# VectorE sums the second modulation group, and part of the convolution moves between the steps of attention

## What was changed

VectorE multiplies each chunk of modulation group 1 by the column of the conditioning vector that belongs to it and adds the products up over the eight contraction blocks, for both vectors. That is 16 passes over 128 x 2048 elements, two chunks ahead of the convolution's input and two ahead of the convolution. The sum goes to a buffer that the late projections have not yet written. What is left, the sum over the partitions, TensorE does after the `va` projection with a stationary operand of zeros and one column of ones, in eight matmuls in place of 32. The ring's slots of these four chunks are released by VectorE. The load loop is written out. Of the 30 looped taps of the convolution 12 stay ahead of attention, and 18 are done three at a time at six places between the steps of attention.

```diff
@@ -23,6 +23,8 @@
 RPB_ROWS, RPB_COLS = 2 * WIN_ROWS - 1, 2 * WIN_COLS - 1
 CONV_W = 31
 PAD = CONV_W // 2
+CONV_GAP = 3
+CONV_FIRST = CONV_W - 6 * CONV_GAP
 NE, TOPK = 32, 4
 SLOTS = 32
 GROUPS = P // SLOTS
@@ -65,6 +67,14 @@
 C_MERGE = _c
 C_OUT = C_MERGE + 3 * len(BRANCHES)
 N_TRUNK = C_OUT + 2
+
+C_SUMMED = C_MOD[1]
+
+
+def used_count(c):
+
+    return c + 1 - (sum(p <= c for p in C_SUMMED) if c < C_PROJ[EARLY] else 0)
+
 
 GATES_AHEAD, GATES_AFTER = [[4], [5], [7], []], [[], [6], [], []]
 MERGES_AHEAD, MERGES_AFTER = [[], [], [], [2, 3]], [[], [], [0, 1], [4, 5, 6, 7]]
@@ -166,6 +176,7 @@
 
         va_tok = zf[:, Z["cg"] * TOK:(Z["cg"] + 4) * TOK].rearrange("p (s c) -> p s c", s=2)
         acc = zblocks("cu")
+        mod_acc = zf[:, Z["qm"] * TOK:Z["qm"] * TOK + 2 * 2048].rearrange("p (s n) -> p s n", s=2)
         branch_out = {"c": zblocks("cu"), "a": zblocks("qa"), "m": zblocks("om")}
 
         rows = carve_all(mf, [("b", [2, TOK], MH), ("g", [2, TOK], MH), ("w", [2, L], MH)])
@@ -186,7 +197,7 @@
         c_out = abias[:, :, :].rearrange("p (h e) k -> p h e k", h=MH)
         sm = carve_all(small, [("amax", [NH, 2]), ("aneg", [NH, 2]), ("asum", [NH, 2]), ("arec", [NH, 2]),
                                ("cols", [10, MH]), ("em", [4, MH]), ("wsrc", [MH, 2]), ("den", [4]),
-                               ("hsum", [8]), ("hvar", [8]), ("mlast", [2], MH), ("eps", [1])])
+                               ("hsum", [8]), ("hvar", [8]), ("mlast", [2], MH), ("eps", [1]), ("pick", [33])])
         eps = sm["eps"]
 
         def sig_gate(u):
...
@@ -346,15 +357,11 @@
             sp.dma_start(kctx[:, :, :], k_ctx_t).then_inc(S["ctx_in"], 16)
             sp.dma_start(vctx[:, :], v_ctx).then_inc(S["ctx_in"], 16)
             sp.dma_start(cinit[:, :, :, :], c_init_t).then_inc(S["ctx_in"], 16)
-            rounds = N_TRUNK // RING
-            with sp.Fori(1, rounds) as r:
-                for s in range(RING):
-
-                    sp.wait_ge(S["chunk_used"], r * RING + (s + 1 - RING))
-                    sp.dma_start(ring[:, slot_of(s), :], trunk_w[bass.ds(r * RING + s, 1)].rearrange(
-                        "o p n -> (o p) n")).then_inc(chunk_in[slot_of(s)], 16)
-            for c in range(rounds * RING, N_TRUNK):
-                sp.wait_ge(S["chunk_used"], c - RING + 1)
+            for c in range(RING, N_TRUNK):
+                if c - RING in C_SUMMED:
+                    sp.wait_ge(S["mods_summed"], C_SUMMED.index(c - RING) + 1)
+                else:
+                    sp.wait_ge(S["chunk_used"], used_count(c - RING))
                 sp.dma_start(ring[:, slot_of(c), :], trunk_w[c]).then_inc(chunk_in[slot_of(c)], 16)
 
             def load_expert(e, i, j):
@@ -487,7 +494,7 @@
 
             def keep_mod(g):
 
-                act.wait_ge(S["chunk_used"], C_MOD[g][-1] + 1)
+                act.wait_ge(S["chunk_used"], C_PROJ[EARLY] if g == 1 else used_count(C_MOD[g][-1]))
                 if g == 2:
                     act.wait_ge(S["mod_turned"], MOD_CHUNKS)
                 func(mod_rows[g], mod_bank[g][:, :], ACT.Copy).then_inc(S["mod_kept"], 1)
@@ -498,7 +505,7 @@
 
 
             def keep_proj(i):
-                act.wait_ge(S["chunk_used"], C_PROJ[i] + 1)
+                act.wait_ge(S["chunk_used"], used_count(C_PROJ[i]))
                 for b in range(4):
                     func(z[:, 4 * i + b, :], bank[2 * (i % 2) + b // 2][:, (b % 2) * TOK:(b % 2 + 1) * TOK],
                          ACT.Identity, bias=pcol("b_in", 4 * i + b)).then_inc(S["proj_kept"], 1)
...
@@ -524,9 +530,9 @@
                 func(rows["w"][:, d, :], negm[:, d, L:TOK], ACT.Exp, bias=minit[:, d:d + 1]
                      ).then_inc(S["w_ready"], 1)
             keep_proj(2)
-            keep_mod(1)
             keep_proj(3)
             keep_proj(4)
+            keep_mod(1)
             keep_mod(2)
 
             act.wait_ge(S["proj_kept"], 4 * EARLY)
@@ -788,6 +794,8 @@
             dve.memset(apad[:, :, :, :], 0.0).then_inc(S["pads_made"], 1)
             dve.memset(vmt[:, :, :, P:P + 1], 1.0).then_inc(S["pads_made"], 1)
             dve.memset(cond, 0.0).then_inc(S["pads_made"], 1)
+            link(dve.memset(sm["pick"], 0.0))
+            dve.memset(sm["pick"][:, 1:2], 1.0)
             dve.wait_ge(S["cond_sig"], 1)
             dve.tensor_tensor(cond[:, :, 0:2], cond[:, :, 0:2],
                               pcol("cond", 0, 2 * KD).rearrange("p (k s) -> p k s", k=KD), ALU.mult
@@ -801,6 +809,27 @@
                                          amask[:, :].unsqueeze(1).to_broadcast([P, 4, L]), ALU.mult, ALU.add
                                          ).then_inc(S["bias_ready"], 1)
 
+            def sum_mods(j):
+
+                c = C_SUMMED[j]
+                arrived(dve, c)
+                w = ring[:, slot_of(c), :].rearrange("p (k n) -> p k n", k=2)
+                if j:
+                    dve.wait_ge(S["mods_summed"], j)
+                for i in range(2):
+                    for s in range(2):
+                        column = cond[:, 2 * j + i, s:s + 1]
+                        if i + j == 0:
+                            ins = dve.tensor_scalar(mod_acc[:, s, :], w[:, i, :], column, None, ALU.mult)
+                        else:
+                            ins = dve.scalar_tensor_tensor(mod_acc[:, s, :], w[:, i, :], column, mod_acc[:, s, :],
+                                                           ALU.mult, ALU.add)
+                    if i == 0:
+                        link(ins)
+                ins.then_inc(S["mods_summed"], 1)
+
+            sum_mods(0)
+            sum_mods(1)
 
             dve.wait_ge(S["cg_sig"], 1)
             dve.wait_ge(S["pads_made"], 1)
@@ -835,6 +864,8 @@
             dve.tensor_scalar(negm, negm, -1.0, None, ALU.mult).then_inc(S["rows_ready"], 1)
             link(dve.tensor_copy(sm["mlast"][:, 0:1], rows["b"][:, 0, L - 1:L]))
             link(dve.tensor_copy(sm["mlast"][:, 1:2], rows["b"][:, 1, 0:1]))
+            sum_mods(2)
+            sum_mods(3)
 
 
             dve.wait_ge(S["glu_done"], 1)
@@ -846,12 +877,17 @@
             for b in range(4):
                 dve.tensor_scalar(accs[b], conv_in(b, 0), pcol("w_dw", b * CONV_W), pcol("b_dw", b),
                                   ALU.mult, ALU.add).then_inc(S["conv_step"], 1)
-            with dve.Fori(1, CONV_W) as w:
-                for b in range(4):
-                    dve.wait_ge(S["conv_step"], w * 4 + (b + 1 - 4))
-                    tap = par[:, bass.ds(w + (PC["w_dw"] + b * CONV_W), 1)]
-                    dve.scalar_tensor_tensor(accs[b], conv_in(b, w), tap, accs[b], ALU.mult, ALU.add
-                                             ).then_inc(S["conv_step"], 1)
+
+            def conv_taps(first, last):
+
+                with dve.Fori(first, last) as w:
+                    for b in range(4):
+                        dve.wait_ge(S["conv_step"], w * 4 + (b + 1 - 4))
+                        tap = par[:, bass.ds(w + (PC["w_dw"] + b * CONV_W), 1)]
+                        dve.scalar_tensor_tensor(accs[b], conv_in(b, w), tap, accs[b], ALU.mult, ALU.add
+                                                 ).then_inc(S["conv_step"], 1)
+
+            conv_taps(1, CONV_FIRST)
 
             def att_scores(i):
 
@@ -890,11 +926,14 @@
             for p in range(NH // 2):
                 att_probs(2 * p)
                 att_probs(2 * p + 1)
+                if p:
+                    conv_taps(CONV_FIRST + (2 * p - 1) * CONV_GAP, CONV_FIRST + 2 * p * CONV_GAP)
                 att_turned(2 * p)
                 att_turned(2 * p + 1)
                 if p < NH // 2 - 1:
                     att_scores(2 * p + 2)
                     att_scores(2 * p + 3)
+                    conv_taps(CONV_FIRST + 2 * p * CONV_GAP, CONV_FIRST + (2 * p + 1) * CONV_GAP)
                 att_out(p)
 
 
...
@@ -1291,8 +1329,9 @@
                 for b in range(4):
                     ins = product(C_PROJ[i], b, h, bank[2 * (i % 2) + b // 2][:, (b % 2) * TOK:(b % 2 + 1) * TOK])
                 ins.then_inc(S["chunk_used"], 1)
-                for c in range(C_PROJ[i] + 1, C_PROJ[i + 1]):
-                    mod_sum(c)
+                for c in C_MOD[2]:
+                    if C_PROJ[i] < c < C_PROJ[i + 1]:
+                        mod_sum(c)
 
             part_sum(0)
             pe.wait_ge(S["consts_made"], 1)
@@ -1309,8 +1348,6 @@
             part_product(1, 2)
             for i in range(2):
                 part_product(i, 3).then_inc(S["chunk_used"], 1)
-            for c in range(C_PROJ[1] + 1, C_PROJ[2]):
-                mod_sum(c)
 
             pe.wait_ge(S["gate_in"], 48)
             for k in range(KD):
@@ -1320,6 +1357,13 @@
             ins.then_inc(S["gates_summed"], 1)
             for i in range(2, EARLY):
                 project(i)
+            pe.wait_ge(S["mods_summed"], MOD_CHUNKS)
+            for s in range(2):
+                for q in range(4):
```

(13 more changed lines are left out.)

## The program it belongs to

```python
sh1, sc1, g1, sh2, sc2, g2 = jnp.split(ctx_cond @ w_mod[l] + b_mod[l], 6, axis=-1)   # ctx_cond = silu(c_ctx)
h = _rmsnorm(xp, norm1_g[l]) * (1 + sc1) + sh1
...
qa, ka, va, cu, cg, qm, km, vm, om, gm, ga, gc, gmx = _split_in(h @ lp['w_in'] + lp['b_in'])
y_a = _neighbourhood_attention(qa, ka, va, k_ctx, v_ctx, lp['rpb'])
y_c = _conformer_conv(cu, cg, lp['w_dw'], lp['b_dw'], lp['cln_g'], lp['cln_b'])
y_m, _ = _mlstm_branch(qm, km, vm, om, gm, lp['mnorm_g'], C0, n0, m0)
mix = _merge(y_a, y_c, y_m, ga, gc, gmx, lp)
xp = xp + g1 * mix
h = _rmsnorm(xp, norm2_g[l]) * (1 + sc2) + sh2
xp = xp + g2 * _moe(h, lp)
```

## The kernel as it stood

| | |
|---|---|
| time, median of 3 | 1298.89 us |
| profiled execution, its time | 1298.23 us |
| profiled execution, its span | 1296.5 us |
| TensorE matmul busy | 1111.7 us (86%) |
| VectorE busy | 359.9 us (28%) |
| ScalarE busy | 234.7 us (18%) |
| DMA, mean over the span | 367 GB/s |
| chain that ended last, by engine | PE 53%, DMA 42%, DVE 2%, ACT 1% |

### One profiled run, no edit

How to read it: one execution, slowest core, us unless ns; L and a number is a source line. 1 busy time by engine, 2 the same in 40 slices (tenths; PEclk the granted TensorE clock), 3 DMA queues, 4 the chain that set the end, 5 groups by cost and what they waited for, 6 DMA issues and landing times.

```text
span 1296.5 us, 25658 instructions
## 1 busy us (share of the span) xinstructions
PE 1111.7 (86%) x10254; PEld 568.4 (44%) x10255; DVE 359.9 (28%) x1067; ACT 234.7 (18%) x500; POOL 6.2 (0%) x24
## 2 busy tenths in 40 slices
PE   6999999999999979977996878776796688979795
PEld 4777887888853423322332323222232232323232
DVE  2189224422332212221221222211121122222122
ACT  2231236311141111110110111100010011111012
POOL 1000000000000000000000000000000000000000
PEclk8999999999999989999998999988898898999897
DMA  9999431433769999999999999999999999999996
GB/s 400 422 375 383 145 130 65 147 134 137 308 251 382 430 427 428 428 428 428 429 428 429 429 429 428 428 429 428 429 429 429 429 428 429 429 429 429 429 427 277
DMA packets 35780, 476.30 MB, mean 367 GB/s; under 512 B 3933, under 2 KB 5341, under 8 KB 6911
## 3 DMA queue, kind: packets, MB, share of 16 engines
q1 hardware_dynamic: 34192, 474.18, 87.3%
q10 hardware_dynamic: 1550, 1.58, 0.4%
HBM read 473.65 MB, written 2.10 MB: 367 GB/s over the span
## 4 chain that ended last, share of the span: by engine, by line
PE 53%; DMA 42%; DVE 2%; ACT 1%; issue 1%; SPq 0%; DVEq 0%
DMA big<-in_w_down 31%; PE low L1218 14%; PE bank L1743 14%; DMA big<-in_w_gu 9%; PE bank L1780 7%; PE low L1447 3%; PE bank L1218 2%; PE low L1233 2%; DMA big<-in_trunk_w 1%; PE bank L1705 1%; PE bank L1669 1%; ACT h L469 1%; PE bank L1250 1%; PE bank L1750 1%; PE bank L1675 1%
## 5 line engine op out<-in xcount | busy, mean ns | idle before, releaser
L1743 PE MATMUL bank<-big,h 128*32 128x512 f32 x2816 | 368.3, 649 | 105.1 <-DMA big<-in_w_gu 91.3
L1743 PEld LDWEIGHTS bank<-big,h 128*32 128x32 f32 x2816 | 83.6, 114 | 312.1 <-issue 159.1
L1780 PE MATMUL bank<-big,h 128*32 128x256 f32 x2816 | 179.4, 397 | 38.9 <-DMA big<-in_w_down 30.2
L1218 PE MATMUL low<-h,big 128*128 128x256 f32 x832 | 184.6, 381 | 0.0
L1218 PEld LDWEIGHTS low<-h,big 128*128 128x128 f32 x832 | 156.5, 190 | 24.7 <-issue 3.2
L469 ACT ACTIVATE h<-h 128x256 f32<-128x256 f32 x44 | 18.3, 417 | 719.6 <-DVE h L1165 719.6
L1780 PEld LDWEIGHTS bank<-big,h 128*32 128x32 f32 x2816 | 87.0, 113 | 135.7 <-DMA big<-in_w_down 42.2
L469 ACT ACT_TABLE_LOAD x68 | 87.2, 1283 | 5.0 <-PE bank L1483 1.7
L1176 DVE TENSOR_TENSOR side<-bank,side 128x256 f32<-128x256 f32 x44 | 18.7, 425 | 234.4 <-PE bank L1780 234.4
L1083 DVE TENSOR_SCALAR side<-iota,work 128x32 f32 (+1 forms) x90 | 17.4, 239 | 191.0 <-issue 190.9
L1104 DVE TENSOR_TENSOR h<-bank,h 128x256 f32<-128x256 f32 x45 | 19.1, 425 | 148.1 <-PE bank L1669 148.1
(11 more groups left out here) (275 smaller groups left out, 744.9 us busy)
## 6 DMA issues: line engine op xcount, KB each, us to landing
big<-in_w_gu SPq DMA_DIRECT2D x128, 2048.0 KB, 26.5
big<-in_w_down SPq DMA_DIRECT2D x63, 2048.0 KB, 27.2
big<-in_trunk_w SPq DMA_DIRECT2D x32, 2048.0 KB, 11.9
x<-in_x_t SPq DMA_DIRECT2D x1, 1024.0 KB, 4.8
big<-in_w_down SPq DMA_DIRECT2D x1, 1024.0 KB, 29.7
big<-in_w_down SPq DMA_DIRECT2D x2, 512.0 KB, 31.8
out_y_tok<-x SPq DMA_DIRECT2D x3, 256.0 KB, 2.5
big<-in_c_init_t SPq DMA_DIRECT2D x1, 516.0 KB, 30.4
```

The lines of the kernel that those rows point to most:

```text
L1218: ins = pe.matmul(to, w[:, k, b * P:(b + 1) * P], src[:, k, :], start=k == 0, stop=k == KD - 1, skip_group_check=half is not None)
L1743: ins = pe.matmul(up_sum(q), mo["xg"][:, k % 2, k // 2, :], up_weights(expert_slot(e, j), i, q), start=False, stop=k == KD - 1, skip_group ...
L1780: ins = pe.matmul(bank[7][q * SLOTS:(q + 1) * SLOTS, 0:QW], mo["actt"][:, k % 2, k // 2, :], down_weights(expert_slot(e, GU_CHUNKS + j), i ...
```

## Expected

It took TensorE to bound the kernel up to about 370 us and the DMA behind that. Removing 7.2 us and adding 1.8 us nets 5.4 us, all on the path, giving 1293.8 us, range 1291.5 to 1297.5.

## Timing with the edit

Faster: a run takes 0.55% less time than it did.

The changed kernel takes 1290.39 us, the median of ten executions (1288.6 to 1295.61). The kernel before took 1298.15 us in the ten executions beside them (1296.51 to 1300.07). The ratio is 0.9945, with a 95% interval of 0.9932 to 0.9958.

What follows compares the result with a forecast made beforehand.

Steps and rivals of the forecast that it cites:

- TensorE is rid of 7.2 us: Modulation group 1: four chunks' work removed saves TensorE 7.2 us, eight new matmuls cost 1.8 us, net 5.4 us.
- What it saves arrives at the end whole: The expert-weight stream starts when TensorE releases ring slots, so the trunk's saving, net 5.4 us, should reach the end whole.
- A pass of VectorE over 2048 columns: On VectorE, a pass over 2048 columns takes about 2.3 us, and 16 of them about 36 us.
- The first half of the passes: Half fall into the 14 us wait ahead of the convolution's input, delaying it some 4 us, absorbed by the gates' arrival.
- The taps that leave make room: Other passes push the convolution back 18 us, but 72 taps, 29 us, leave; attention's first step starts at about 115 us.
- The taps fit into the waits: In attention, twelve taps take 4.8 us and fit into VectorE's waits of 5.7 and 5.4 us.
- The rival: Passes take 4.5 us; `qm` weights land near 135 us, TensorE wants them at 111; about 1318 us. Chance of slower: 0.06.
- the last step: Whole kernel: the net 5.4 us, all on the path, gives 1293.8 us, range 1291.5 to 1297.5.

## Review

### Why the prediction had the mechanism and missed the time

The main cause of the gain is that TensorE, which is never idle between 50 and 175 us, is rid of most of modulation group 1. In the trace this is 5.5 us: from the end of the projections `cu` and `cg` to the first scores it takes 58.8 us where it took 64.3, in both profiles of the changed kernel. With only TensorE's share put back, and all of VectorE's work kept, the stretch took 64.3 us again and the whole kernel 1297.28 us, against 1296.21 of the kernel before on the same chip (ratio 1.0006, 0.9996 to 1.0016).

Point by point:

- TensorE is rid of 7.2 us and gets 1.8 us of new work, net 5.4: right. The trace shows 5.5.
- What it saves arrives at the end whole: right as far as the profiles show. The first profile of the changed kernel was 7.1 us ahead at the first scores, of which 1.6 came from the beginning, and it was still 7.1 us ahead at the first expert matmul (370.5 against 377.6). At the last gate and up weights, with the DMA engines busy all along (share 1.01 from 450 to 1200 us), it was 7.4 us ahead (1266.02 against 1273.38). The second profile was 4.6 us ahead at 450 us and 4.5 there.
- A pass of VectorE over 2048 columns takes 2.3 us: right, 13.98 us for six. The two passes that only multiply took 1.24 us each, so that all 16 took 35.1 us, and 36 were said.
- The first half of the passes delays the convolution's input by some 4 us, and the wait for the gates absorbs that: right. The input came at 62.88 us, where it was 60.49 before with a beginning 1.6 us longer, and VectorE was through with the gates at 73.8, where it was at 75.9.
- The taps that leave make room: right. Attention's first step was to start at about 115 us and started at 114.71. With all taps ahead of attention the kernel took 1316.41 us in one execution, since TensorE waited 20.9 us for the first probabilities. The split alone, without the sums, changed nothing (ratio 0.9998, 0.9988 to 1.0008): it pays for the sums and has no gain of its own.
- The taps fit into the waits: right. The waits of 5.7 and 5.4 us fell to 0.7 and 0.6, and TensorE stayed busy.
- The rival, a pass of twice the length that makes TensorE wait for the ring, did not come. The passes kept their 2.3 us.

What failed is the last step, from a net saving of 5.4 us to a time of 1293.8 with a lower end of 1291.5, only 2.3 us below. It put two things at nothing. The first is the time that it started from, the median of three executions, 1298.89: ten gave 1298.15, which is 0.7 of the 1.1 us by which the measured 1290.39 lies below the range. The second is the rest of the kernel, which it took to be the same in every execution. The changed kernel was measured twice, in ten executions and a profile, and on another occasion in nine and a profile. These 19 executions range from 1288.58 to 1296.16 us. In the profiles the stretches that the change does not touch differ by more than the room. The beginning, up to the end of `cu` and `cg`, took 54.9 and 55.9 us in the two profiles of the changed kernel, and 56.4 before. The expert weights took 905.8 and 908.7, and 907.5 before. The end took 10.5 and 10.9, and 11.4 before. The first profile had all three on the short side, which is 4.2 us of its 9.7. The second had 5.0 us in all.

A part of these differences is the granted TensorE clock. The kernel before had two stretches at the lower of its two levels (1.2 in place of 2.4 GHz) in the beginning, from 16 and from 26 us, and the first profile of the changed kernel had one, from 17 us. The second profile had one, from 26 us, and another at the first expert pass, with a granted clock of 0.50 from 371 to 374 us, where it was 1.00 in the first. There 16 records of matmuls took 3.10 us in place of 1.92. The longer beginning (1.1 us) and this pass (1.2 us) are 2.3 of the 4.7 us by which the second profile is longer than the first. No instruction of the change was found that sets the clock: with the written-out loads and the memsets alone the ratio was 0.9997 (0.9988 to 1.0005).

So the repeated measurement gives 4.9 us (2.9 to 7.0), and the first gave 7.1 (5.5 to 8.8). TensorE's 5.5 us lie in both intervals, in the first at its very edge. Whether the change has a fixed gain beyond them, of up to 1.5 us, stays open. Of the 1.7 us by which the first profile's expert weights were quicker than before (905.8 against 907.5), 1.4 came behind the last gate and up weights, where the last down weights made TensorE wait 2.1 us in the other two profiles and not in this one. The cause of that is open.

### What to carry to other kernels

Where one engine is busy in every stretch and another stands idle beside it, the work that moves is worth its own duration on the busy one, and the other engine's cost counts only where a wait ends on it. Lay that cost into its waits one by one, and make room before a deadline by moving other work past it: here 35 us of new work hid only because 29 us of taps moved into waits of 5.7 and 5.4 us. A forecast of a few microseconds needs a starting time from more than three executions, and a range that holds what the untouched stages differ by from one execution to the next. A test that leaves out a result which later work depends on can change the amount of that work.

### What the runs showed of the hardware

The granted clock of TensorE fell behind gaps of 1.3 us in some executions and not in others, so that executions of one kernel differ in where it is low. The timeline of the kernel before, in its beginning:

```profile
15.99 5.38 PE L1233 MATMUL low<-h,big 128*128 128x256 f32 x16 [1.33 <-DVE h L784]
...
25.98 8.85 PE L1233 MATMUL low<-h,big 128*128 128x256 f32 x32 [1.32 <-DVE h L784]
```

The changed kernel, first profile:

```profile
16.78 5.39 PE L1272 MATMUL low<-h,big 128*128 128x256 f32 x16 [1.33 <-DVE h L790]
...
26.10 7.16 PE L1272 MATMUL low<-h,big 128*128 128x256 f32 x32 [1.32 <-DVE h L790]
```

The changed kernel, second profile:

```profile
17.56 3.71 PE L1272 MATMUL low<-h,big 128*128 128x256 f32 x16 [1.33 <-DVE h L790]
...
25.51 8.85 PE L1272 MATMUL low<-h,big 128*128 128x256 f32 x32 [1.32 <-DVE h L790]
```

The trace has two records for each of these float32 matmuls. The same 16 records take 3.71 us in one profile and 5.39 us in the other, and the same 32 take 7.16 or 8.85, behind the same gap of 1.3 us. The granted clock from 18 to 20 us was 0.58, 0.50 and 1.00 in the three profiles in this order, and from 27 to 30 us it was 0.51, 1.00 and 0.58. One such stretch costs 1.7 us. The Trainium skill, "TensorE: Matmul & The Clock Gate", section "What's actually happening", says that one kernel can show different numbers of slow matmuls at its start from run to run, and the two profiles of the changed kernel agree.

VectorE's pass over 2048 float32 columns took 1.24 us with one tensor input (two passes in 2.48 us) and 2.33 with two (six passes in 13.98 us). The Trainium skill, "VectorE: DVE Perf Modes", section "The perf-mode tier table (the rule you actually need)", gives 1227 ns for `tensor_scalar` and 2293 ns for `tensor_tensor` at this size in float32, and the trace agrees, with the scaled add (`scalar_tensor_tensor`), which that table does not list, in the place of the latter.

Four matmuls of TensorE with a stationary operand of 32 columns that write to the four 32-partition quarters of a bank cost together what one of them costs alone. With all of them in place 16 took 3.6 us, and with only two left, each without its three neighbours, these two took 1.8 us.
